# Setup work and the sample group's staging moved around in the first pass of a decoder layer on eight cores

**Trace summary.** One profiled execution on the slowest core, in us unless ns is written; L12 is line 12 of the kernel. 1 busy time (PEld: TensorE's weight loads), 2 busy tenths in 40 slices (PEclk: granted clock), 3 DMA queues, 4 the chain that ended last, 5 costly groups with the idle time before them and its releaser, 6 DMA issues.

```text
span 1988.6 us, 32419 instructions; the slowest of 8 cores (1953.8 to 1988.6 us)
## 1 busy us (share of the span) xinstructions
PE 1492.9 (75%) x10050; PEld 785.9 (40%) x10050; DVE 1032.0 (52%) x1647; ACT 862.5 (43%) x1665; POOL 560.4 (28%) x752
## 2 busy tenths in 40 slices
PE   2569758658756778875868788896778788878886
PEld 1334434324323334443534344443444334435543
DVE  3627446335525677741224677752336677743443
ACT  2436536323313456653412565653334556644321
POOL 3313223131121223430111223443331223434411
PEclk9789889888878899997988899997898889998998
DMA  9477798794333735446797624448773644438855
GB/s 192 76 153 132 122 135 118 139 173 153 126 103 95 149 59 93 91 114 158 171 210 195 150 44 90 84 125 249 210 211 99 138 85 86 107 106 254 245 171 180
DMA packets 129670, 277.79 MB, mean 140 GB/s; under 512 B 14544, under 2 KB 87568, under 8 KB 110288
## 3 DMA queue, kind: packets, MB, share of 16 engines
q0 software_dynamic: 32320, 187.25, 45.5%
q1 hardware_dynamic: 97184, 88.47, 14.7%
HBM read 351.32 MB, written 55.02 MB: 204 GB/s over the span
## 4 chain that ended last, share of the span: by engine, by line
PE 42%; DMA 21%; DVE 13%; issue 11%; ACT 7%; POOL 3%; SPq 2%; DVEq 1%; ACTq 0%; POOLq 0%
PE psb L102 35%; DMA spx<-stg 6%; PE psb L101 4%; PE psb L105 3%; DVE cacc L130 3%; DMA slab<-cv 2%; DMA slab<-wcat 2%; SPq L152 2%; DVE t L120 1%; DMA s_h0n<-sts 1%; DMA slab<-ck 1%; DMA mv_p<-vf 1%; DMA ssm_s<-s_h0n 1%; DVE s_cacc L130 1%; ACT E L117 1%
## 5 line engine op out<-in xcount | busy, mean ns | idle before, releaser
L102 PE MATMUL psb<-hT,slab 128*128 128x512 bf16 x2560 | 608.7, 390 | 18.6 <-DVE CBm L120 12.6
L102 PEld LDWEIGHTS psb<-hT,slab 128*128 128x128 bf16 x2560 | 250.7, 100 | 316.2 <-issue 54.6
L130 DVE SCALAR_TENSOR_TENSOR cacc<-cext,cwT,cacc 128x512 f32<-128x512 f32 x288 | 231.0, 810 | 27.0 <-POOL cext L133 5.1
L120 POOL TENSOR_TENSOR xdd<-xdt,ecd 128x512 bf16<-128x512 bf16 x64 | 69.0, 1079 | 407.1 <-DVE xdt L120 298.3
L102 PE MATMUL psb<-slab,hT 128*128 128x512 bf16 x512 | 133.0, 411 | 39.8 <-DMA slab<-wcat 28.3
L130 DVE SCALAR_TENSOR_TENSOR MT<-E,CBm 128x512 bf16<-128x512 f32 x128 | 103.3, 818 | 109.1 <-ACT E L117 107.6
L117 ACT ACTIVATE gt<-psb 128x512 f32<-128x512 f32 x96 | 56.5, 597 | 202.4 <-PE psb L102 202.2
L102 PE MATMUL psb<-ysT,slab 128*128 128x512 bf16 x512 | 121.9, 397 | 7.3 <-DMA slab<-wb 7.3
L152 POOL DMA_DIRECT2D slab<-wb x70 | 39.5, 565 | 252.4 <-PE psb L102 187.5
L117 ACT ACTIVATE cacc<-psb,cbT,cwT 128x512 f32<-128x512 f32 x96 | 74.9, 780 | 74.9 <-PE psb L102 68.3
L102 PE MATMUL psb<-SelR,lhsE 108*128 108x512 bf16 x136 | 53.6, 394 | 67.2 <-ACT E L117 65.3
(11 more groups left out here) (318 smaller groups left out, 2834.9 us busy)
## 6 DMA issues: line engine op xcount, KB each, us to landing
slab<-wcat POOLq DMA_DIRECT2D x76, 1024.0 KB, 12.4
slab<-wb POOLq DMA_DIRECT2D x70, 1024.0 KB, 7.3
wb<-wcat POOLq DMA_DIRECT2D x16, 1024.0 KB, 14.3
s_h0n<-sts SPq DMA_DIRECT2D x64, 256.0 KB, 5.7
ssm_s<-s_h0n SPq DMA_DIRECT2D x64, 256.0 KB, 5.5
xt<-xp SPq DMA_DIRECT2D x22, 512.0 KB, 7.8
slab<-ck POOLq DMA_DIRECT2D x8, 1024.0 KB, 13.7
slab<-cv POOLq DMA_DIRECT2D x8, 1024.0 KB, 13.6
```

Of the source, the lines that this page charges most:

```text
L102: return self.e.matmul(out, lhsT=lhsT, rhs=rhs, start=start, stop=stop)
L120: return Dry() if self.e is None else self.e.tensor_tensor(out=out, in0=in0, in1=in1, op=op)
L130: return Dry() if self.e is None else self.e.scalar_tensor_tensor(out=out, in0=in0, scalar=scalar, in1=in1, op0=op0, op1=op1)
```

**Old kernel.**

| | before |
|---|---|
| time, median of 3 runs | 1992.64 us (1979.16 to 2078.29) |
| profiled execution, its own time | 1990.35 us |
| span of its slowest core (of 1953.8 to 1988.6) | 1988.6 us |
| TensorE busy | 1492.9 us (75%) |
| VectorE busy | 1032.0 us (52%) |
| ScalarE busy | 862.5 us (43%) |
| GpSimd busy | 560.4 us (28%) |
| DMA from GpSimd (casting), share of 16 engines | 45.5% |
| DMA from SyncE, share of 16 engines | 14.7% |
| `spx<-stg` in the chain that ended last | 6% |

**Task.**

```python
h = rmsnorm(x, norm_w)
u_pool, z_pool, z_ssd, xbc, dt_raw, q, z_att, gates = split(h @ w_in)
mk, mv = rmsnorm(mem, mem_norm_w) @ w_mem_k, ... @ w_mem_v      # prompt only; both are outputs
y_pool = pool_mixer(u_pool) * silu(z_pool)                      # windows 2/4/8/16
xs, B, C = split(silu(causal_dwconv(xbc)))                      # 4 taps
y_ssd  = rmsnorm((ssd_scan(xs, softplus(dt_raw), A, B, C) + d_skip * xs) * silu(z_ssd))
y_att  = attention(q, mk, mv) * silu(z_att)
x = x + sum(sigmoid(gate_b) * (y_b @ w_b)) @ w_out              # then a final rmsnorm
```

**Modification.**

- `SelR` (1 where the partition, modulo 32, is the column) is built by VectorE at its start from three column blocks of the identity, instead of a memset and three affine selects on GpSimd; GpSimd's other constants are made ahead of its wait for the first prompt rows.
- The sample rows get a buffer of their own (`xs_t`) and are loaded right behind the prompt's rows; the small parameters come after.
- The norms of the memory rows stand between the convolution blocks of the first seam, not behind them.
- The keys of the memory are staged in `kf0`, `kf1` and a staging buffer, the values in `kvf`; waits of later writers follow.
- The rides use six staging buffers (A, B, C, D, F, P) in the order given by a string; each waits for the earlier ride in the same buffer.
- The copy of the pooling state (`pool_s`, DRAM to DRAM) is issued after the memory's outputs instead of near the start.

```diff
+    xs_t = sb.alloc("xs_t", 1024, F32)
+    kv = [[kf0.a(0, [1, 512]), kf0.a(512, [1, 512]), kf1.a(0), stg2[1].a(0)], [kvf.a(i * 512, [1, 512]) for i in range(4)]]
+    stgF = sb.alloc("stgF", 512, F32)
+    STG = {"A": (stg, "stg_out"), "B": (stg2[1], "stgB_out"), "F": (stgF, "stgF_out"), "C": (xr[0], "stgX_out"), "D": (cacc[2], "stgX_out"), "P": (p32, "stgX_out")}
+    STG_OF = dict(zip(SLABS, "ACAAFBAFBAFBAFADAP"))
...
@@ pool_setup
+        e.memset(lhsE.a(0), -1.0).then_inc(*nxt())
...
+        e.memset(hst_b.a(0), 0.0).then_inc(*mark("const", "all"))
         e.wait_ge(*at("xt1_in", 0, 1))
         e.wait_ge(*at("xr1_in", 0, 3))
         load_slabs(e, NSLAB - 1)
         for j in range(4):
             pool_root(e, 0, j)
         pool_root(e, "s", 0)
-        e.memset(SelR.a(0), 0.0)
...
-        for part in range(3):
-            e.wait_ge(*last())
-            e.asel(SelR.a(0, [128, 32], [1, 128]), SelR.a(0, [128, 32], [1, 128]), [[-1, 32], [0, 128]], ALU.not_equal, 1.0, -32 * part, 1).then_inc(*nxt())
...
+    def dve_sel(e):
+        w = CBm.a(0, [1, 32])
+        e.wait_ge(*at("const", "ident"))
+        e.tt(w, ident_f.a(0, [1, 32]), ident_f.a(32, [1, 32]), ALU.add).then_inc(*mark("D_hi", "sel", 0))
...
+        e.cp(SelR.a(0, [128, 32], [1, 128]), CBm.a(0, [1, 32], [0, 128])).then_inc(*mark("D_hi", "sel", 2))
...
@@ act_seam (pe_seam, dve_seam and pool_seam in the same way)
                 if n == 3 and t == 0:
                     act_ride(e, "BC0")
+                    for j in range(2):
+                        act_norm(e, "mem", j)
+                if n in (6, 7) and t == 0:
+                    act_hT(e, "mem", n - 6, mhT, 256)
...
             act_ride(e, "X0")
-            for j in range(2):
-                act_norm(e, "mem", j)
-                act_hT(e, "mem", j, mhT, 256)
...
@@ act_q, the first groups of pass 0
-        else:
-            e.wait_ge(*at("kv1_out", 1))
-            e.wait_ge(*at("kvb", 1, 1, 1))
+            if i8 >= 6:
+                e.wait_ge(*ride_out("X3"))
+        elif i8 >= 2:
+            e.wait_ge(*at("kv1_out", 0))
+            e.wait_ge(*at("kvb", 0, 0, 1))
...
@@ act_ride
-        if n:
-            e.wait_ge(*at("stg_out", RIDE[n - 1]))
+        place = STG_OF[name]
+        earlier = [x for x in RIDE[:n] if STG_OF[x] == place]
+        if earlier:
+            e.wait_ge(*ride_out(earlier[-1]))
+        elif place == "B":
+            e.wait_ge(*at("kv1_out", 0))
...
         e.wait_ge(*filled(*key))
-        e.act(stg.a(0), pf[bd.of(*key)].a(0), AF.Silu if name[:2] in ("AP", "ZS") else AF.Copy).then_inc(*free(*key))
+        e.act(STG[place][0].a(0, [1, 512]), pf[bd.of(*key)].a(0), AF.Silu if name[:2] in ("AP", "ZS") else AF.Copy).then_inc(*free(*key))
...
@@ sp_program
+        sp_norm(e, "s", 0, xs_d, 0)
         sp_setup(e)
-        sp_norm(e, "s", 0, xs_d, 0)
```

More of the change, by code:

```diff
@@ L323, in build, with ride_out @@
     sb.ptr = at_yp
[L324 to L329, removed]
+    kf0 = sb.alloc("kf0", 1024, F32)
+    stg2 = [stg2, sb.alloc("stgB", 512, F32)]
+    sb.ptr = at_yp + 8192 + 2048
+    kf1 = sb.alloc("kf1", 512, F32)
+    sb.ptr = at_ysT + 4096
+    xs_t = sb.alloc("xs_t", 1024, F32)
+    kv = [[kf0.a(0, [1, 512]), kf0.a(512, [1, 512]), kf1.a(0), stg2[1].a(0)], [kvf.a(i * 512, [1, 512]) for i in range(4)]]
+    sb.ptr = at_yp + 8192 + 6144
+    stgF = sb.alloc("stgF", 512, F32)
+    STG = {"A": (stg, "stg_out"), "B": (stg2[1], "stgB_out"), "F": (stgF, "stgF_out"), "C": (xr[0], "stgX_out"), "D": (cacc[2], "stgX_out"), "P": (p32, "stgX_out")}
+    STG_OF = dict(zip(SLABS, "ACAAFBAFBAFBAFADAP"))
+    def ride_out(name):
+        return at(STG[STG_OF[name]][1], name)
     hfin_at = at_ysT
@@ L423, in pool_setup @@
         e.asel(gt_p.a(0), gt_p.a(0), [[-1, 128]], ALU.is_gt, 0.0, 0, 1).then_inc(*mark("const", "tri"))
+        e.memset(lhsE.a(0), -1.0).then_inc(*nxt())
+        e.wait_ge(*last())
+        e.asel(lhsE.a(0, [128, 4], [1, 128]), lhsE.a(0, [128, 4], [1, 128]), [[-3, 4], [0, 128]], ALU.is_ge, 0.0, -96, 1).then_inc(*nxt())
+        e.wait_ge(*last())
+        e.asel(lhsE.a(0, [128, 4], [1, 128]), lhsE.a(0, [128, 4], [1, 128]), [[3, 4], [0, 128]], ALU.is_ge, 0.0, 98, -1).then_inc(*nxt())
+        e.wait_ge(*last())
+        e.ts(mask_p.a(0), tri_p.a(0), -1.0, 30000.0, ALU.add, ALU.mult)
+        e.memset(hst.a(0), 0.0)
+        e.memset(hst_b.a(0), 0.0).then_inc(*mark("const", "all"))
         e.wait_ge(*at("xt1_in", 0, 1))
@@ L429, in pool_setup @@
         pool_root(e, "s", 0)
-        e.memset(SelR.a(0), 0.0)
-        e.memset(lhsE.a(0), -1.0).then_inc(*nxt())
-        e.wait_ge(*last())
-        e.asel(lhsE.a(0, [128, 4], [1, 128]), lhsE.a(0, [128, 4], [1, 128]), [[-3, 4], [0, 128]], ALU.is_ge, 0.0, -96, 1).then_inc(*nxt())
-        e.wait_ge(*last())
-        e.asel(lhsE.a(0, [128, 4], [1, 128]), lhsE.a(0, [128, 4], [1, 128]), [[3, 4], [0, 128]], ALU.is_ge, 0.0, 98, -1).then_inc(*nxt())
-        for part in range(3):
-            e.wait_ge(*last())
-            e.asel(SelR.a(0, [128, 32], [1, 128]), SelR.a(0, [128, 32], [1, 128]), [[-1, 32], [0, 128]], ALU.not_equal, 1.0, -32 * part, 1).then_inc(*nxt())
[L439 to L442, removed]
         e.dma(wgrp.a(0, [256, 8], [1, 256]), bass.AP(w_grp_d.h, 0, [[256, 128], [128 * 256, 8], [1, 256]])).then_inc(*mark("wgrp_in", by=16))
@@ L464, in dve_setup @@
         e.tt(diag_lo.a(0, [128, 16], [1, 128]), ident_b.a(0, [0, 16], [1, 128]), D_lo.a(0, [1, 16], [0, 128]), ALU.mult).then_inc(*mark("diag"))
+    def dve_sel(e):
+        w = CBm.a(0, [1, 32])
+        e.wait_ge(*at("const", "ident"))
+        e.tt(w, ident_f.a(0, [1, 32]), ident_f.a(32, [1, 32]), ALU.add).then_inc(*mark("D_hi", "sel", 0))
+        e.wait_ge(*at("D_hi", "sel", 0))
+        e.tt(w, w, ident_f.a(64, [1, 32]), ALU.add).then_inc(*mark("D_hi", "sel", 1))
+        e.wait_ge(*at("D_hi", "sel", 1))
+        e.cp(SelR.a(0, [128, 32], [1, 128]), CBm.a(0, [1, 32], [0, 128])).then_inc(*mark("D_hi", "sel", 2))
     def pe_setup(e):
@@ L485, in xt_of @@
     def xt_of(n):
-        return xr[n - 2] if n in (2, 3) else xt[n % 2]
+        return xr[n - 2] if n in (2, 3) else xs_t if n == 4 else xt[n % 2]
     def xt_in(n):
-        return "xr%d_in" % (n - 2) if n in (2, 3) else "xt%d_in" % (n % 2)
+        return "xr%d_in" % (n - 2) if n in (2, 3) else "tail_in" if n == 4 else "xt%d_in" % (n % 2)
     def sp_norm(e, who, j, src, row0):
         n = chunk_no(who, j)
-        if n >= 4:
-            e.wait_ge(*at("xn", *chunks[n - 4 if n < 6 else n - 2]))
+        if n >= 5:
+            e.wait_ge(*at("xn", *chunks[{5: 1, 6: 0}.get(n, n - 2)]))
         e.dma(xt_of(n).a(0), src.a(row0 * 1024, [1, 1024])).then_inc(*mark(xt_in(n), who, j, by=16))
@@ L505, in act_norm @@
             e.wait_ge(*at("xn", *chunks[n - 2]))
-        elif n > 6:
+        elif n > 4:
             if j < 2:
@@ L590, in act_mem @@
                     key = ("kv", wi, cb, mc)
-                    if wi:
+                    if wi == 0:
                         e.wait_ge(*at("xn", "mem", 1))
+                        e.wait_ge(*at("rowsX_out", "X0"))
                     e.wait_ge(*filled(*key))
@@ L613, in sp_mem @@
                     e.wait_ge(*freed("kv", wi, cb, mc))
-                e.dma(od.a(mc * 128 * 1024, [1, 1024]), vf[mc].a(0) if wi else kvf.a(mc * 1024, [1, 1024])).then_inc(*mark("kv%d_out" % mc, wi, by=16))
+                if wi:
+                    e.dma(od.a(mc * 128 * 1024, [1, 1024]), kvf.a(mc * 1024, [1, 1024])).then_inc(*mark("h%d_out" % mc, "mv", by=16))
+                elif mc:
+                    for cb in range(2):
+                        e.dma(od.a(mc * 128 * 1024 + cb * 512, [1, 512]), (kf1, stg2[1])[cb].a(0)).then_inc(*mark("kv1_out", 0, by=16))
+                else:
+                    e.dma(od.a(0, [1, 1024]), kf0.a(0)).then_inc(*mark("kv0_out", 0, by=16))
     def pool_mem(e):
@@ L997, in act_yT @@
         else:
-            e.wait_ge(*at("kv0_out", 1))
-            e.wait_ge(*at("kv1_out", 1))
+            for mc in range(2):
+                e.wait_ge(*at("h%d_out" % mc, "mv"))
             e.wait_ge(*at("kvb", 1, 1, 1))
@@ L1003, in act_yT @@
             if g == 3:
-                e.wait_ge(*at("stg_out", "AP3"))
+                e.wait_ge(*ride_out("QU3"))
                 e.wait_ge(*at("shT_out"))
@@ L1106, in dve_grp @@
                 e.wait_ge(*at("xn", "mem", 1))
-                e.wait_ge(*at("kv0_out", 1))
-                if g >= 2:
-                    e.wait_ge(*at("rowsX_out", "X0"))
+                e.wait_ge(*at("kv0_out", 0))
+                if g == 2:
+                    e.wait_ge(*ride_out("ZS2"))
                 if g == 3:
@@ L1165, in act_softmax @@
         e.wait_ge(*at("nmax", t, h, pr))
+        if (t, h, pr) == (0, 0, 0):
+            e.wait_ge(*ride_out("X0"))
         for jj in range(2):
@@ L1250, in pe_seam @@
                     pe_ride(e, "BC0")
+                if n in (5, 6) and t == 0:
```

(55 more changed lines are left out.)

**Estimate beforehand.** The prediction took pass 0 to be bound by waits more than by an engine, with transfers limiting the gain. 20 us at the start plus 52 behind it made 72; 1992.6 - 72 gave 1920 us, range 1885 to 1962.

**After the run.** The edit saved 0.68% of the run time.

The changed kernel takes 1973.83 us (median of 11 runs) against 1992.64 us before; the ratio is 0.9932 (95% interval 0.9906 to 0.9957): 0.7% faster, where 3.6% was forecast. The ratio compares undisturbed executions alone, while the medians also take in those in which one die ran some per cent slower at a lower granted clock. The profiled execution has a span of 1972.3 us.

A forecast was written before the change was run, and what follows sets the result against it.

The forecast's parts named there:

- The start: Start of pass 0: of 30 us of chain in SelR (17 us) and late sample rows (13 us), 20 us counted as gain.
- the 52 us from behind the start: Pass 0 after its start: value output (27 us) and ride stores leaving the chain were counted as 52 us won.
- The bound by the transfers: First 400 us: 309 us of transfers leave at most about 90 us; three quarters to four fifths counted, 72 us.
- The rival, slower at 2005 us: Pass 0: earlier slabs collide with casts and ride stores, first norms delayed, gains eaten, about 2005 us; "slower" had chance 0.04.

**Why the prediction was wrong.**

**Main cause.** The change took the ride stores' wait away and ran into the next one. The output rows of the four QU rides, in 16 KB stores, go through a second buffer, which the change left shared with the rows of the X and BC rides, and in the new order of work these stores came to land late. They stand in the changed kernel's chain with 46.5, 35.1, 15.7 and 33.3 us, 130.6 us in all, where the ride stores had 113 us before. Told as waiting time, ScalarE and VectorE stood 92.8 us for the two kinds of store, against 85.9 us before. Giving each QU ride a row buffer of its own (rows apart, below), with the waits that this needs and nothing else, took the ratio to before from 0.9932 to 0.9809 (1942.2 us). And the stores are late because 16 cast copies and the slab loads keep the DMA engines full: without the casts in pass 0 a row store landed in 1.8 us (median) instead of 28.2, neither buffer was waited for, and pass 0 reached its merge 89 us sooner. The change itself made them a little later by moving a 448 KB copy, DRAM to DRAM, right ahead of the first of them: with the copy near the start again the first one's piece of the chain fell from 43.2 to 46.6 us on all eight cores to 26.7 to 33.2 us on four of them.

**The start: right, and then given back.** I counted 20 us from SelR and the sample load. The matmul from which the first convolution blocks run on starts at 45.8 us instead of 64.6, and the B transpose of group 0 comes 20 us sooner (106.9 against 126.8 us); and ScalarE's first copy of q, which no longer waits for the value store, 33 us sooner (116.1 against 149.1). But the first QU row store then held up ScalarE's next row copy, with 46.5 us in the chain, and at the next group's transpose only 4 us of lead were left. The forecast added the start's gain to the end without asking what the engines would meet sooner.

**The step that failed: the 52 us from behind the start.** The prediction let the value store (27 us of chain) and the ride stores (113 us) go, and let the transfers alone limit what that wins. Both did leave the chain, as I said. But that a wait leaves the chain was counted as time, with nothing else in its place, and at the first load of the merge the changed kernel was 9 us ahead, not 72. I followed the one buffer that the chain named. The copy behind it in the same function waits on another shared buffer, and on the profiled core of the kernel before its stores landed in 1.8 us (median), as they were issued in the lulls that the first wait made (a DMA share of 0.33 to 0.68). That number belonged to the old order of work, and it did not hold in the new one (29.1 us). Other cores of the same profile gave a hint: on four of the eight, ScalarE already waited 18.5 to 25.9 us for these stores.

**The bound by the transfers: the work was right, the share to be won was not reached.** I let transfers bound the first 400 us at 309 us of DMA work, leaving 90 us to win, and counted 72 of them. Taken to the same point of the work, the first load of the merge (before, changed, rows apart, no casts; the last two numbers are the DMA share and GB/s):

```profile
0.00:441.70 441.70, 286.92 (x1998) 157.24 (x1998) 209.99 (x341) 184.49 (x359) 128.13 (x176) 0.88 0.79 136
0.00:432.30 432.30, 282.34 (x1998) 154.60 (x1998) 197.48 (x344) 184.76 (x359) 111.45 (x172) 0.88 0.84 140
0.00:403.50 403.50, 281.14 (x1998) 155.03 (x1998) 198.02 (x344) 185.33 (x359) 111.01 (x172) 0.91 0.89 149
0.00:343.60 343.60, 277.73 (x1998) 153.74 (x1998) 200.06 (x344) 185.11 (x359) 103.42 (x156) 0.96 0.62 122
```

The DMA engines were busy for 349 us before, 363 us after and 359 us with the rows apart, and idle for 93, 69 and 44 us. Even with the rows apart the kernel gained 1.9%, about 38 us, and not 72: the DMA share was then 1.00, 0.99 and 0.90 from 100 to 400 us, and slabs, casts and stores were waited for in turn. Not all that is missing there is the transfers' doing. On four cores of that run, the slowest among them, a small load at the start came late; the other four, with a share of 0.92 to 0.93, reached the merge at 376.8 to 379.1 us and ended at 1902.8 to 1914.8 us, where the cores before ended at 1953.8 to 1988.6 us. So whether three quarters of the idle DMA time was too much to count stays open; the slowest core, which sets the time, did not get it. Without the casts the engines were busy for 213 us: by the difference, an estimate, the casts make some 150 us of the DMA work in pass 0.

**The rival, slower at 2005 us, did not come.** It said that ScalarE, released earlier, would ask for slabs earlier, that these would collide with casts and ride stores, and that VectorE's new work would delay the first norms. The collision came, with the row stores as the ones held up, and ate most of the forecast gain, not all of it. The norms did not lose to VectorE: the first began at 22.7 us instead of 20.8, behind prompt rows that landed at 19.8 us instead of 17.9.

**What stays open.** How the 0.7% splits is only roughly known. Put back to one ride buffer, the changed kernel took 0.9976 (0.9954 to 0.9999), so the ride buffers brought about 0.4% and the start the rest, but the intervals touch. The pooling copy (448 KB), which the change moved behind the value stores, probably costs the change something: with it near the start the ratio was 0.9887 (0.9851 to 0.9923) against 0.9932 (0.9906 to 0.9957), and the row stores landed sooner on every core (10.7 to 17.7 us in the median, against 18.0 to 28.2); the size of it is not settled, as the intervals overlap. With the rows apart moving it made no difference that could be measured (0.9791 and 0.9809).

**What to carry to other kernels.**

When a wait for a buffer's store is to be removed, list every buffer that the same engine refills around it, and what each store's landing would be without the lull that the old wait made: a store that lands in 1.8 us in a drained moment can take 30 to 45 us in a full one. When a wait on a small transfer is long, look at what fills the DMA engines before adding buffers; a second buffer hides one store, while leaving out bulk copies shortened all of them here (issuing them later was not tried). Read such a landing on several cores: the slowest one's can be the lucky one. And compare a lead at landmarks down the pass, group by group: a gain at the start is worth what is left of it at the end.

**What the runs showed of the hardware.**

A 16 KB store from SyncE's queue landed in 1.8 us (median) where GpSimd's casts were left out, and in 28.2 us where they ran, though the two were issued by different engines; 256 KB ride stores went from 2.2 to 21.8 us. The Trainium skill, in "DMA: Bandwidth & Descriptors", section "Issuing engines are not separate DMA queues", says that DMAs of the scalar, sync and GpSimd engines run on the same 16 DMA engines and interleave; this case's landings agree with it.

The small parameter loads at the start can be late by themselves. The last of them (`A_bc<-alog`, 16 KB) landed 9.0 to 19.6 us after its issue on most cores of the eight profiles, and 33.0 to 40.7 us after it on some: on four of eight cores with the rows apart, on one with the rows apart and the pooling copy near the start, on one with the rows apart and one ride buffer, on two with one ride buffer alone, and on none before and in the changed kernel. The changed kernel and these four issue the same loads up to there. `B_tm` of group 0 was then at 117.6 to 127.3 us, instead of 102.2 to 108.4 in the changed kernel. What makes the difference was not tried.

From 160 to 180 us, with every compute engine idle, TensorE's granted clock in the changed kernel was 0.50, the lower level (1.2 GHz). It was 0.76 on average in the 20 us after, when matmuls had begun again, and 1.00 from 200 to 220 us. The first 16 matmuls behind the wait (`psb<-hT,slab`, 128x512) took 5.71 us, where 16 of the same shape took 3.62 us at 46.7 us, at a granted clock of 1.00: this wait cost some 2 us more than its own length.
